# Attention times values, issued per head instead of per pair of heads, in a float32 decoder layer

**Trace summary.** One profiled execution on the slowest core, in us unless ns is written; L12 is line 12 of the kernel. 1 busy time (PEld: TensorE's weight loads), 2 busy tenths in 40 slices (PEclk: granted clock), 3 DMA queues, 4 the chain that ended last, 5 costly groups with the idle time before them and its releaser, 6 DMA issues.

```text
span 2056.5 us, 25324 instructions
## 1 busy us (share of the span) xinstructions
PE 2027.3 (99%) x9622; PEld 1678.8 (82%) x9622; DVE 1118.1 (54%) x1406; ACT 938.2 (46%) x1186; POOL 0.2 (0%) x4
## 2 busy tenths in 40 slices
PE   7999999999999999999999999999999999999997
PEld 6888888888888888877778888888888888888886
DVE  5454544455455545866667775654554454444444
ACT  5544444444454444445553465544444444444443
POOL 0000000000000000000000000000000000000000
PEclk9999999999999999999999999999999999999999
DMA  8556555556655557565432365465666565655553
GB/s 284 186 192 188 189 186 192 186 191 208 210 192 187 194 161 222 176 201 154 134 130 76 121 207 170 158 193 186 193 186 192 184 192 187 213 189 193 193 194 133
DMA packets 198822, 376.41 MB, mean 183 GB/s; under 512 B 13152, under 2 KB 19680, under 8 KB 198624
## 3 DMA queue, kind: packets, MB, share of 16 engines
q1 hardware_dynamic: 195984, 372.97, 55.9%
q10 hardware_dynamic: 2768, 2.48, 0.4%
HBM read 373.31 MB, written 2.10 MB: 183 GB/s over the span
## 4 chain that ended last, share of the span: by engine, by line
PE 96%; DVE 1%; ACT 1%; DMA 1%; issue 0%; SPq 0%; DVEq 0%; ACTq 0%
PE psum L1409 90%; PE psum L1420 2%; PE psum L1678 1%; PE psum L1596 1%; PE psum L1629 1%; PE psum L1609 0%; DVE w_lo L875 0%; ACT w_hi L480 0%; DMA ident<-c_ident 0%; DMA w_raw<-in_w_out 0%; DMA w_raw<-in_w_in 0%; PE psum L1818 0%; PE psum L1575 0%; PE psum L1662 0%; PE psum L1622 0%
## 5 line engine op out<-in xcount | busy, mean ns | idle before, releaser
L875 DVE TENSOR_TENSOR w_lo<-w_raw,w_hi 128x1024 fp32r<-128x1024 f32 x696 | 851.4, 1225 | 890.2 <-ACT w_hi L480 888.3
L480 ACT ACTIVATE w_hi<-w_raw 128x1024 fp32r<-128x1024 f32 x696 | 736.7, 1060 | 1051.7 <-PE psum L1409 1020.8
L1409 PE MATMUL psum<-w_hi,xT_hi 128*128 128x512 f32 (+1 forms) x1824 | 715.6, 392 | 11.9 <-DVE w_lo L875 8.6
L1409 PE MATMUL psum<-w_hi,xT_lo 128*128 128x512 f32 (+1 forms) x1824 | 709.5, 389 | 0.0
L1409 PE MATMUL psum<-w_lo,xT_hi 128*128 128x512 f32 (+1 forms) x1824 | 709.3, 389 | 0.0
L1409 PEld LDWEIGHTS psum<-w_hi,xT_hi 128*128 128x128 f32 x1824 | 343.6, 188 | 87.6 <-issue 13.9
L1409 PEld LDWEIGHTS psum<-w_hi,xT_lo 128*128 128x128 f32 x1824 | 343.6, 188 | 71.2
L1409 PEld LDWEIGHTS psum<-w_lo,xT_hi 128*128 128x128 f32 x1824 | 343.9, 189 | 68.4
L1409 PE MATMUL psum<-w_hi,ffT_hi 128*128 128x512 f32 x800 | 312.5, 391 | 0.0
L1409 PE MATMUL psum<-w_hi,ffT_lo 128*128 128x512 f32 x800 | 311.4, 389 | 0.0
L1409 PE MATMUL psum<-w_lo,ffT_hi 128*128 128x512 f32 x800 | 311.2, 389 | 0.0
(11 more groups left out here) (216 smaller groups left out, 852.0 us busy)
## 6 DMA issues: line engine op xcount, KB each, us to landing
w_raw<-in_g SPq DMA_DIRECT2D x176, 512.0 KB, 3.5
w_raw<-in_u SPq DMA_DIRECT2D x176, 512.0 KB, 3.5
w_raw<-in_d SPq DMA_DIRECT2D x176, 512.0 KB, 4.3
w_raw<-in_w_in SPq DMA_DIRECT2D x88, 512.0 KB, 3.9
w_raw<-in_w_out SPq DMA_DIRECT2D x32, 512.0 KB, 3.5
w_raw<-in_cw SPq DMA_DIRECT2D x8, 512.0 KB, 3.8
w_raw<-in_wk SPq DMA_DIRECT2D x8, 512.0 KB, 4.4
w_raw<-in_wq SPq DMA_DIRECT2D x8, 512.0 KB, 3.8
```

The costliest lines, as they stand in the source:

```text
L480: nc.scalar.activation(w_hi[:, slot], w_raw[:, slot], ACT.Copy).then_inc(w_hi_ready, 1)
L875: nc.vector.tensor_tensor(w_lo[:, slot], w_raw[:, slot], w_hi[:, slot].bitcast(F32), ALU.subtract)\
L1409: mm = nc.tensor.matmul(dst[:, t, 0:width], act_t, w[:, slot, kk, 0:width], start=(first and kk == 0 and n == 0), stop=(last and kk == KT_ ...
```

**Old kernel.**

| what | value |
|---|---|
| median (lowest to highest) of three runs | 2058.23 us (2056.95 to 2058.44) |
| profiled execution: its own time, its span | 2058.23 us, 2056.5 us |
| PE busy | 2027.3 us (99%) |
| PE weight load (PEld) busy | 1678.8 us (82%) |
| DVE busy | 1118.1 us (54%) |
| ACT busy | 938.2 us (46%) |
| chain that ended last, PE's share | 96% |
| line 1629 (`values`), records on PE | 192, from 942.9 to 1085.0 us |
| granted TensorE clock | 0.994 of full speed |

**Task.**

```python
p_c = masked_softmax(s_c, cmp_end[None, :] <= tpos[:, None])
o_c = jnp.einsum('bgrqn,bgnd->bgrqd', p_c.astype(vc.dtype), vc)
...
p_s = masked_softmax(s_s, mask_s)
o_s = jnp.einsum('bgrqm,bgqmd->bgrqd', p_s.astype(v_sel.dtype), v_sel)
...
p_w = masked_softmax(s_w, mask_w)
o_w = jnp.einsum('bgrqk,bgkd->bgrqd', p_w.astype(vwb.dtype), vwb)
...
o = jnp.sum(gates.astype(outs.dtype) * outs, axis=0)
```

**Change tried.**

`values` takes one head (m, from 0 to 31) instead of an item of two. All matmuls of a call write one half of the partitions. It waits for the one copy that it reads, and raises `pv_done` by one. In the loop the call for the odd head of the item before stands after the first transposition, and the call for the even head of the present item after the second one, with a slot between; the call for the last head follows the loop. `takeT` and its wait on `pv_done` are as they were.

```diff
-            def values(i):
-                t, h = i // 8, 2 * (i % 8)
+            def values(m):
+                i, hh = m // 2, m % 2
+                t, h = i // 8, 2 * (i % 8) + hh
                 g, r = h // REP, h % REP
                 nk = 1 if t == 0 else 2
                 k = 2 * t + g
-                pe.wait_ge(pT_ready, 2 * i + 2)
+                pe.wait_ge(pT_ready, m + 1)
                 if r == 0:
                     if k:
                         pe.wait_ge(o_taken, k)
...
+                half = slice((r % 2) * DH, (r % 2 + 1) * DH)
                 for b in range(2):
                     for kk in range(nk):
-                        for hh in range(2):
-                            c0 = C_KV + 256 * (b + 1) + 128 + g * DH
-                            mm = nc.tensor.matmul(psum[hh * DH:(hh + 1) * DH, 7, (r // 2) * P:(r // 2 + 1) * P],
-                                                  z_n[:, kk, c0:c0 + DH],
-                                                  probT[:, hh, (b * nk + kk) * P:(b * nk + kk + 1) * P], start=False,
-                                                  stop=(b == 1 and kk == nk - 1), skip_group_check=True)
-                mm.then_inc(pv_done, 2)
+                        c0 = C_KV + 256 * (b + 1) + 128 + g * DH
+                        mm = nc.tensor.matmul(psum[half, 7, (r // 2) * P:(r // 2 + 1) * P], z_n[:, kk, c0:c0 + DH],
+                                              probT[:, m % 2, (b * nk + kk) * P:(b * nk + kk + 1) * P], start=False,
+                                              stop=(b == 1 and kk == nk - 1), skip_group_check=True)
+                mm.then_inc(pv_done, 1)
...
                 if i >= 2:
                     turn_p(2 * i - 4)
                     if i > 2:
-                        values(i - 3)
+                        values(2 * i - 5)
                 slot(2 * i + 1)
                 if i >= 2:
                     turn_p(2 * i - 3)
-            values(15)
+                    values(2 * i - 4)
+            values(31)
```

**Forecast.** The prediction took PE to bound the attention stretch. Early items, late items and the end of the loop summed as 8 x 0.29 + 7 x 0.74 - 0.24 = 7.3 us more, so 2065.5 us, range 2061.0 to 2069.0.

**Effect.** Run time went up by 0.6%.

The changed kernel took 2069.62 us (median; 2068.99 to 2071.43), the kernel before 2058.34 us beside it: 11.3 us slower, ratio 1.006 with a 95% interval of 1.0049 to 1.0073.

What follows compares the result with a forecast made beforehand.

Steps and rivals of the forecast that it cites:

- the lost partner: `values` on PE: passes of a call share one output half, so run singly at 0.11 us instead of 0.064.
- the price of a call: `values` on PE: each pass 0.11 us, so a late item costs 1.76 us instead of 1.02, an early one 0.88 instead of 0.59.
- The 8 passes of scores: Scores on PE: 1.07 us where one behind the other would take about 1.76, read as two row halves working side by side.
- early items: Early items' `values` on PE: 0.88 us instead of 0.59, 0.29 more each, counted 8 times.
- late items but the last: Late items' `values` on PE: 2 x 0.88 = 1.76 us instead of 1.02, 0.74 more each, counted 7 times.
- end of the loop: Next-to-last head fits into PE's 1.3 us wait; only the last head's 0.88 us follows instead of 1.12, 0.24 less.
- PE sets the end: Attention stretch: PE busy 15 of 15 us, DVE and ACT some 9; each microsecond added to PE's queue reaches the end.
- ACT's 6.0 us of waiting for the values: Nine waits of ACT that the change removes; claimed worth nothing, as ACT is not the limit.
- The case for the other side: Half-width passes need 0.064 us even alone; PE work stays, last wait shrinks about 1 us: 2057.2 us; no separate chance.

**Why the prediction had the direction right and the size too small.**

The forecast was 7.3 us more (2065.5 us, range 2061.0 to 2069.0). The changed kernel took 2069.62 us against 2058.34, 11.3 us more, just above the range. A pass here is one record of PE in the trace, two for each float32 matmul, and a call is one run of `values`.

**The main cause is the lost partner, and it was named rightly.** Before, the two heads of an item wrote the two halves of the output partitions, and their half-width passes ran in pairs. The change puts other work between the two heads, so that a pass finds none to run beside. In the trace of before the passes of a late call start 5 to 8 ns apart within a pair and, after the first, 101 to 104 ns from pair to pair; in the changed kernel each starts 109 to 110 ns behind the one before it. With the changed kernel's calls left in place, but each call's passes spread over both halves, the time was 2061.35 us, 2.9 us over before instead of 11.3: 8.4 of the 11.3 us are this loss (by the traces 9.6 of the 12.7 us by which the stretch of the attention grew). The Trainium skill, in "TensorE: Matmul & The Clock Gate", Part 3, "Packing small matmuls — row/col tiling", says that small matmuls which are given different tile positions in the array run concurrently. The trace agrees, as a pass of a pair moves the chain by (1.02 - 0.59) / 8 = 0.054 us and a single one by (1.02 - 0.58) / 4 = 0.110 us.

**The step that failed is the price of a call.** The prediction took 1.02 us for 16 passes as a rate of 0.064 us each, and priced the new calls as passes times 0.11 us: 0.44 and 0.88 us. They measured 0.58 and 1.02 us. A call of half-width passes also has a fixed part of about 0.14 us (0.58 - 4 x 0.11), and one call for each head instead of one for two heads pays it twice. Both lines of the kernel before gave it away: 8 records in 0.59 us and 16 in 1.02 us are 0.054 us for each record and 0.16 us at the start, not 0.064 us for each. The 8 passes of scores, of 256 columns each, which the prediction read only as a sign of work side by side, held the same hint: four pairs at 0.22 us (twice the 0.11 us of 128 columns) make 0.88 us, and they took 1.07. By terms:

| term | predicted us | measured us |
|---|---|---|
| early items | 8 x 0.29 = 2.3 | 16 x 0.58 - 8 x 0.59 = 4.6 |
| late items but the last | 7 x 0.74 = 5.2 | 14 x 1.02 - 7 x 1.02 = 7.1 |
| end of the loop | -0.24 | 2.78 - 2.79 = 0.0 |
| unit behind two of the even heads' calls | not seen | 2 x 0.2 = 0.4 |
| wait and start at the second group's first head | not seen | 0.5 + (1.13 - 0.89) = 0.7 |
| sum | 7.3 | 12.8 (the stretch shows 12.70) |

**The fixed part is the change of width on PE.** With full-width passes in the same calls and places, a call took 0.45 and 0.89 us and the next projection unit 2.75 us instead of 2.95, although each pass wrote twice as much. PE's weight loads stood still for 0.17 us ahead of 27 of the 32 half-width calls; ahead of full-width calls that pause is gone, and so are 15 of the 23 pauses ahead of projection units (the other 8 stand behind scores). The Trainium skill, in "TensorEngine Tiling (Array Packing)", "Key Properties", says: "Changing tiling mode (not just tile) drains the TensorE". The runs agree with that in their numbers, some 0.14 us on the way in and 0.2 us on the way out, and in the pauses of the loads; that a drain is the mechanism they do not show by themselves.

**PE sets the end: right.** In the profiled executions the end came 14.4 us later: the 12.7 us by which the stretch grew, 1.3 us from ahead of it and 0.4 us from behind it. So what was added to PE's queue was not taken up by any other engine. ACT's 6.0 us of waiting for the values vanished, as the change lets its copy go one head earlier, and bought nothing: ACT's wait for the projection units' buffers grew from 64.7 to 85.8 us.

**The end of the loop: half right.** PE's wait of 1.3 us for the last copy shrank to 0.2 us, with the next-to-last head in the gap. But the last call lasted 1.10 us where 0.88 was counted and 1.12 had stood before, so from the last projection unit to the end of the last call it is 2.78 us against 2.79.

**The case for the other side** (a half-width pass needs only 0.064 us even alone, 2057.2 us) is refuted by the 0.110 us that a single pass took, as the forecast had it.

**What to carry to other kernels.**

Two matmuls that each use half of PE's columns took the time of one full-width one here only while they stood close together in PE's queue; before splitting such a pair to relieve another engine, look whether that engine is on the chain at all. Take the cost of a short run of matmuls from two lengths in the trace, as a start and a slope, since splitting a run doubles the start. And count how often PE goes from full-width to half-width work and back: each round trip cost some 0.35 us here.

**What was not expected of the hardware.**

Alternation in the program was not needed: four passes of one half followed by four of the other took 0.59 us, as long as alternating ones. With eight and eight, the second half's passes began beside the fifth of the first and the call took 1.51 us, between 1.02 with alternation and an estimated 1.9 us one by one; so the reach was about four passes in these calls.
